# Five edits at once in a kernel of four mixer layers: score banks, angle order, half units, selection, products of ones

## The diff under test

Five edits are made together.

- Attention: the banks of `psum` that a turn uses are numbered from the bank of the unit that follows (`following`), and TensorE no longer waits at the end of a turn for the last head's low part. That wait is placed before a later unit or, in the second DSA turn (`chained`), before the first use of the output bank. In MLA the two value units of a pair lie next to each other.
- Start: on VectorE the range reduction of the rotary angles comes behind the first two latent chunks, on ScalarE the two sines too; two groups of small loads are issued apart.
- Recurrence: the halves of a projection unit that stand between a head's small products are cut at other places, and half of a unit is done one step earlier.
- Selection: the scalings of `r_square` and `r_col` go to ScalarE, the refinement of the query factors (`q_refine`) and the scaling of the keys to GpSimd, with another order of a few steps.
- Post-norms of the first block: TensorE multiplies ones by ones (128x128, float32) into `aux[2]`, 5 times before and 15 times after the sum of an MLP's post-norm, 19 times after that of a mixer's.

```diff
@@ TensorE helper, and its places @@
+        def keep_running(pe, n):
+            for _ in range(n):
+                pe.matmul(aux[2][:, 0:P], ones[:], ones[:], start=True, stop=True)
...
                 turns_from(pe, self.st.turns, block)
+                keep_running(pe, 5)
                 self.post.norm.sum(pe)
+                keep_running(pe, 15)
...
                 self.post.norm.sum(pe)
+                keep_running(pe, 19)
@@ class Attention @@
-                self.s_bank = [aux[0], aux[1], psum[2], psum[3]]
-                self.t_bank, self.o_bank = [aux[2], psum[0]], [aux[3], psum[1]]
+            def s_bank(self, s, i):
+                return aux[s % RING] if s % RING < 2 else psum[(self.following[i] + s % RING - 2) % RING]
+            def t_bank(self, t, i):
+                return psum[(self.following[i] + 2) % RING] if t % 2 else aux[2]
+            def o_bank(self, hh, i):
+                return psum[(self.following[i] + 3) % RING] if hh % 2 else aux[3]
...
-                        if b == 0 and hh >= 2:
+                        if b == 0 and (hh >= 2 or self.chained):
                             pe.wait_ge(*self.out_lo.at(hh - 2, i))
...
                             last.then_inc(self.out.sem, 1)
-                pe.wait_ge(*self.out_lo.at(self.heads - 1, i))
@@ MLA heads, TensorE @@
+                    if i and j == RING - 1:
+                        pe.wait_ge(*at_mla.out_lo.at(MLA_TURN - 1, i - 1))
...
-        V_AFTER = {5: 0, 7: 1, 12: 2, 13: 3}
+        V_AFTER = {5: 0, 6: 1, 12: 2, 13: 3}
+        V_UNIT = (4, 5, PAIR + 4, PAIR + 5)
@@ start, VectorE: these lines move from before the gains to behind take_c(1) @@
             step(dve.tensor_scalar(cycles, cycles, -ROUND, None, ALU.add))
-            for n, part in enumerate(TWO_PI):
-                step(dve.scalar_tensor_tensor(reduced, cycles, -part, reduced if n else angle, ALU.mult, ALU.add))
-            dve.tensor_scalar(reduced, reduced, 3.1415925, -3.1415925, ALU.min, ALU.max).then_inc(angle_ready.sem, 1)
-            dve.wait_ge(*angle_ready.at(0))
-            step(dve.tensor_scalar(cycles, reduced, np.pi / 2, -2 * np.pi, ALU.is_gt, ALU.mult))
-            step(dve.scalar_tensor_tensor(reduced_cos, cycles, np.pi / 2, reduced, ALU.add, ALU.add))
-            dve.tensor_scalar(reduced_cos, reduced_cos, 3.1415925, -3.1415925, ALU.min, ALU.max).then_inc(angle_ready.sem, 1)
@@ recurrence, TensorE @@
-            open_unit(pe, st_hg, 2, 1)
-            for k in range(DC // 2):
-                unit_chunk(pe, st_hg, 2, k, DC, a_hi, a_lo)
+            hg_chunks(2, 1, range(DC - 3))
             hg_inside(0)
+            hg_chunks(2, 1, range(DC - 3, DC - 2))
             hg_keys(0)
-            for k in range(DC // 2, DC):
-                unit_chunk(pe, st_hg, 2, k, DC, a_hi, a_lo)
+            hg_chunks(2, 1, range(DC - 2, DC))
...
             hg_units((0,), 2)
+            hg_chunks(1, 2, range(HG_EARLY))
...
-                hg_units((1,), i + 1)
+                hg_chunks(1, i + 1, range(HG_EARLY, DC))
@@ selection: GpSimd gets what VectorE had, behind its weight splits @@
+                            if st is st_dsa and j == Q0 + 4:
+                                key_scaled()
+                            if st is st_dsa and j == Q0 + DSA_HEADS - 1:
+                                q_refine(0)
+                            if st is st_dsa_o and j == RING - 2:
+                                q_refine(1)
...
+            act.wait_ge(*r_ready.at(2))
+            act.activation(r_square[:], r_square[:], ACT.Identity, bias=zero, scale=1.0 / DSA_LAT).then_inc(r_factors.sem, 1)
+            act.activation(r_col[:], r_col[:], ACT.Identity, bias=zero, scale=0.5).then_inc(r_factors.sem, 1)
...
-            dve.wait_ge(*r_ready.at(2))
-            dve.tensor_scalar(r_square[:], r_square[:], 1.0 / DSA_LAT, None, ALU.mult).then_inc(r_factors.sem, 1)
...
-                    if b == TB - 1 and n == rounds - 2:
-                        q_refine(0)
...
-                if b == 1:
-                    dve.wait_ge(*n_key.ready())
-                    dve.scalar_tensor_tensor(dsa_kT, dsa_cT, qk_gain[:], rstd, ALU.mult, ALU.mult).then_inc(key_ready.sem, 1)
...
-                if g:
-                    q_refine(g)
```

More of the change, by code:

```diff
@@ L72, in shape_tables @@
     tabs["small"] = np.stack([inv[np.arange(P) % (MLA_ROPE // 2)], np.where(half == 0, -1.0, 1.0),
-                              np.full(P, EPS), np.zeros(P), np.arange(P) < 64, np.arange(P) >= 64], 1).astype(f32)
+                              np.full(P, EPS), np.zeros(P), np.arange(P) < 64, np.arange(P) >= 64,
+                              np.full(P, 3.0)], 1).astype(f32)
     inv2 = (f32(1.0) / np.power(f32(ROPE_BASE), np.arange(0, RET_DK, 2, dtype=f32) / f32(RET_DK))).astype(f32)
@@ L86, in shape_tables @@
     return tabs, hg
-TABLE_WIDTH = {"ident": P, "ones": P, "ones_half": P, "causal": T, "admissible": T, "scan_keep": T, "small": 6,
+TABLE_WIDTH = {"ident": P, "ones": P, "ones_half": P, "causal": T, "admissible": T, "scan_keep": T, "small": 7,
                "ret_cos": T, "ret_sin": T, "ret_decay": RET_HEADS * T}
@@ L228, in program @@
         inv_freq, rope_sign, eps = (tab["small"][:, k:k + 1] for k in range(3))
-        zero, halves = tab["small"][:, 3:4], tab["small"][:, 4:6]
+        zero, halves, three = tab["small"][:, 3:4], tab["small"][:, 4:6], tab["small"][:, 6:7]
         lb = sb("lb", 8 * DC)
@@ L336, in program, with ukv_parts @@
         KVH = MLA_NOPE + MLA_V
+        ukv = kpn(mla_w_ukv[0])
+        def ukv_parts(a):
+            c = a * KVH
+            return [(0, KVH, ukv[:, :, c:c + KVH]), (KVH, MLA_V, ukv[:, :, c + KVH + MLA_NOPE:c + 2 * KVH]),
+                    (KVH + MLA_V, MLA_NOPE, ukv[:, :, c + KVH:c + KVH + MLA_NOPE])]
         st_mla = [stage(1, [
@@ L339, in program @@
                 Slab(MLA_Q // P, 3, lambda i, a=a: uq_parts(a)),
-                plain(mla_w_ukv[0], kc=MLA_KV // P, width=2 * KVH, col=lambda i, a=a: a * KVH))])
+                Slab(MLA_KV // P, 4, lambda i, a=a: ukv_parts(a)))])
             for t in range(0, MLA_HEADS, MLA_TURN)]
@@ L737, in program, with __init__ @@
         class Attention:
-            def __init__(self, heads, turns, scale, pr, pt, row_scale=None):
+            def __init__(self, heads, turns, scale, pr, pt, following, row_scale=None, chained=False):
                 self.heads, self.scale, self.pr, self.pt, self.row_scale = heads, scale, pr, pt, row_scale
+                self.following, self.chained = following, chained
                 self.n = n = heads * TB
@@ L765, in pe @@
                     if s < self.n:
-                        score(s, self.s_bank[s % RING], self.keys(s)).then_inc(self.scores.sem, 1)
+                        score(s, self.s_bank(s, i), self.keys(s)).then_inc(self.scores.sem, 1)
                     t = s - 3
@@ L771, in pe @@
                             k = slice(kb * P, kb * P + P)
-                            last = pe.transpose(self.t_bank[t % 2][:, k], self.pr[t % RING][:, k], ident[:])
+                            last = pe.transpose(self.t_bank(t, i)[:, k], self.pr[t % RING][:, k], ident[:])
                         last.then_inc(self.turned.sem, 1)
@@ L780, in pe @@
                         for kb in range(b + 1):
-                            last = pe.matmul(self.o_bank[hh % 2][:, b * P:b * P + P], values(hh, kb),
+                            last = pe.matmul(self.o_bank(hh, i)[:, b * P:b * P + P], values(hh, kb),
                                              self.pt[t % 2][:, kb * P:kb * P + P], start=kb == 0, stop=kb == b)
@@ L792, in dve @@
                         plain_wait(dve, s % RING)
-                        dve.tensor_tensor_reduce(self.pr[s % RING][:, 0:w], self.s_bank[s % RING][:, 0:w], bias(s), -self.scale,
+                        dve.tensor_tensor_reduce(self.pr[s % RING][:, 0:w], self.s_bank(s, i)[:, 0:w], bias(s), -self.scale,
                                                  -GONE, ALU.add, ALU.min, row_min[:, r]).then_inc(self.masked.sem, 1)
@@ L809, in dve @@
                         dve.wait_ge(*self.out_hi.at(hh, i))
-                        dve.tensor_tensor(out_lo(hh), self.o_bank[hh % 2][:], out_hi(hh).bitcast(F32),
+                        dve.tensor_tensor(out_lo(hh), self.o_bank(hh, i)[:], out_hi(hh).bitcast(F32),
                                           ALU.subtract).then_inc(self.out_lo.sem, 1)
@@ L818, in act @@
                         act.wait_ge(*self.turned.at(t, i))
-                        act.copy(self.pt[t % 2][:, 0:w], self.t_bank[t % 2][:, 0:w]).then_inc(self.turned_out.sem, 1)
+                        act.copy(self.pt[t % 2][:, 0:w], self.t_bank(t, i)[:, 0:w]).then_inc(self.turned_out.sem, 1)
                     if s < self.n:
@@ L829, in act @@
                         act.wait_ge(*self.out.at(hh, i))
-                        act.copy(out_hi(hh), self.o_bank[hh % 2][:]).then_inc(self.out_hi.sem, 1)
```

(94 more changed lines are left out.)

## The program it belongs to

```python
def first_block(...):
    for layer in range(DEPTH):                       # DEPTH = 2
        a = rms_norm(h, norm_gains[layer, 0])
        m = mla_mixer(...) if layer % N_MIXERS == 0 else hgrn2_mixer(...)
        h = h + rms_norm(m, norm_gains[layer, 1])    # post-norm of the mixer
        a = rms_norm(h, norm_gains[layer, 2])
        h = h + rms_norm(sq_relu_mlp(a, mlp_w1[layer], mlp_w2[layer]), norm_gains[layer, 3])

def dsa_mixer(...):                                  # per block of 128 queries
    rel = jax.nn.relu(jnp.einsum('bqhd,bsd->bqhs', qib, ki))
    score = jnp.where(admissible[None], jnp.einsum('bqhs,bqh->bqs', rel, wb), -jnp.inf)
    _, idx = lax.top_k(score, topk)                  # topk = 128
    logits = jnp.einsum('bqhd,bqkd->bqhk', qb, gather(k, idx))
    p = jax.nn.softmax(jnp.where(valid, logits, -jnp.inf), axis=-1)
    return jnp.einsum('bqhk,bqkd->bqhd', p, gather(c, idx))
```

## Where the time went without the edit

| | before |
|---|---|
| median of 3 runs | 2646.51 us (2645.14 to 2648.08) |
| the profiled execution | 2645.55 us, span 2643.7 us |
| TensorE matmul busy | 2568.2 us (97%), 11823 instructions |
| VectorE busy | 1103.6 us (42%) |
| ScalarE busy | 662.7 us (25%) |
| GpSimd busy | 1940.3 us (73%) |
| mean granted TensorE clock | 0.994 of full speed |
| chain that ended last | PE 90%, DVE 6%, issue 1%, ACT 1% |

### Its profile

The page is one execution under the profiler, slowest core; times in us unless marked ns, Lnnn a source line. Parts: engine busy times, 40 slices in busy tenths (PEclk is TensorE's granted clock), DMA queues, the critical chain, the costliest instruction groups (busy, mean ns, idle before and its releaser), DMA issues.

```text
span 2643.7 us, 32593 instructions
## 1 busy us (share of the span) xinstructions
PE 2568.2 (97%) x11823; PEld 2087.8 (79%) x11823; DVE 1103.6 (42%) x1907; ACT 662.7 (25%) x1110; POOL 1940.3 (73%) x1664
## 2 busy tenths in 40 slices
PE   6999999998999899999998999999999999999999
PEld 5777888887788688888776888888877877888887
DVE  6543311126777432112587352525441332643433
ACT  2443210014444321001356221203112022421111
POOL 5455888886666588888580888887967856888784
PEclk9999999999999999999999999999999999999999
DMA  5122233232222223333210233332212212333231
GB/s 155 53 72 64 83 105 99 95 95 64 80 63 80 64 80 96 97 99 98 72 55 26 80 96 96 96 96 94 98 64 95 79 63 80 96 96 100 92 108 68
DMA packets 285701, 224.26 MB, mean 85 GB/s; under 512 B 13363, under 2 KB 278556, under 8 KB 285468
## 3 DMA queue, kind: packets, MB, share of 16 engines
q1 hardware_dynamic: 285020, 222.44, 27.4%
q10 hardware_dynamic: 576, 0.40, 0.1%
HBM read 220.72 MB, written 2.10 MB: 84 GB/s over the span
## 4 chain that ended last, share of the span: by engine, by line
PE 90%; DVE 6%; issue 1%; ACT 1%; DVEq 1%; DMA 0%; POOL 0%; ACTq 0%
PE proj L611 26%; PE proj L613 26%; PE proj L612 26%; PE aux L2199 1%; DVE top L1753 1%; DVEq L1756 1%; PE proj L636 1%; PE proj L641 1%; PE proj L637 1%; PE aux L2003 1%; PE aux L2173 1%; PE aux L840 1%; PE proj L781 1%; PE aux L459 0%; DVE F L805 0%
## 5 line engine op out<-in xcount | busy, mean ns | idle before, releaser
L611 PE MATMUL proj<-a_hi,w_hi 128*128 128x512 f32 x1992 | 795.3, 399 | 1.4 <-DVE a_lo L810 1.4
L613 PE MATMUL proj<-a_hi,w_lo 128*128 128x512 f32 x1992 | 776.8, 390 | 0.0
L612 PE MATMUL proj<-a_lo,w_hi 128*128 128x512 f32 x1992 | 776.2, 390 | 0.0
L1230 POOL TENSOR_TENSOR w_hi<-raw,small 128x512 fp32r<-128x512 f32 x373 | 394.0, 1056 | 443.9 <-PE proj L613 345.9
L1237 POOL TENSOR_TENSOR w_hi<-raw,small 128x512 fp32r<-128x512 f32 (+2 forms) x449 | 487.2, 1085 | 192.4 <-PE proj L613 192.3
L1242 POOL TENSOR_TENSOR w_lo<-raw,w_hi 128x512 fp32r<-128x512 f32 (+2 forms) x449 | 593.2, 1321 | 6.0
L1241 POOL TENSOR_TENSOR w_lo<-raw,w_hi 128x512 fp32r<-128x512 f32 x372 | 484.5, 1302 | 29.2
L611 PE MATMUL proj<-g_hi,w_hi 128*128 128x512 f32 x1200 | 470.0, 392 | 3.7 <-DVE a_lo L810 1.4
L613 PE MATMUL proj<-g_hi,w_lo 128*128 128x512 f32 x1200 | 467.0, 389 | 0.0
L612 PE MATMUL proj<-g_lo,w_hi 128*128 128x512 f32 x1200 | 466.9, 389 | 0.0
L611 PEld LDWEIGHTS proj<-a_hi,w_hi 128*128 128x128 f32 x1992 | 374.7, 188 | 84.5 <-issue 5.3
(11 more groups left out here) (289 smaller groups left out, 2295.9 us busy)
## 6 DMA issues: line engine op xcount, KB each, us to landing
raw<-in_mlp_w SPq DMA_DIRECT2D x64, 1024.0 KB, 5.3
raw<-in_f_w_up SPq DMA_DIRECT2D x88, 512.0 KB, 4.8
raw<-in_b_w_in SPq DMA_DIRECT2D x24, 1024.0 KB, 5.1
raw<-in_hgrn_w_in SPq DMA_DIRECT2D x32, 512.0 KB, 4.9
raw<-in_f_w_down SPq DMA_DIRECT2D x16, 1024.0 KB, 4.9
raw<-in_b_w_out SPq DMA_DIRECT2D x8, 1024.0 KB, 5.0
raw<-in_f_w_down SPq DMA_DIRECT2D x8, 768.0 KB, 4.3
raw<-in_a_w_in SPq DMA_DIRECT2D x5, 1024.0 KB, 5.3
```

The source lines that it names most:

```text
L611: pe.matmul(psum[r][:], w_hi[r][:, w], xh, start=k == 0, stop=False)
L612: pe.matmul(psum[r][:], w_hi[r][:, w], xl, start=False, stop=False)
L613: last = pe.matmul(psum[r][:], w_lo[r][:, w], xh, start=False, stop=k == kc - 1)
L1230: first = pool.tensor_tensor(hi[:, 0:n], src[:, 0:n], nothing.to_broadcast([P, n, P]), ALU.subtract)
```

## A guess before measuring

TensorE, busy 97% of the span, was taken as the bound, with only idle time and reduced clock to win back; 6.5 + 5 + 5 + 8.5 + 1.5 = 26.5 us gave 2620 us, 8 times in 10 between 2610 and 2632 us.

## On the chip

New time over old: 0.9983, so close to no change.

| | before | after |
|---|---|---|
| median | 2647.56 us (20 runs) | 2642.70 us (2641.06 to 2649.90, 20 runs) |
| ratio, 95% interval | | 0.9983 (0.9976 to 0.9989) |
| the profiled execution | 2645.55 us, span 2643.7 us | 2644.38 us, span 2642.0 us |
| TensorE matmul busy | 2568.2 us (97%) | 2589.3 us (98%), 11979 instructions |
| mean granted TensorE clock | 0.994 | 0.992 |

The kernel became 4.9 us faster, where 26.5 us were forecast. The profiled execution of after is one of the slower ones of its twenty, so the two traces differ by 1.7 us only.

A forecast was written before the change was run, and what follows sets the result against it.

The forecast's parts named there:

- half units moved in the recurrent heads: Recurrent heads: moving half units of projection work was to gain 1.5 us.
- The strongest way to a slower kernel: Post-norm products overrun waits without keeping the clock, GpSimd's refinements hold sparse scores and splits longer: 2655 us.
- The start: Kernel start: range reduction of the rotary angles moved behind the first input chunks on VectorE gives back 6.5 us.
- The attention turns: After four attention turns: banks not colliding with the next stage spare TensorE waits of 1.3 us each, 5 us.
- The selection: Sparse attention, first score's 7.6 us wait: scalings and refinements leaving VectorE's chain, second refinement gone too, give 5 us.
- The post-norms' clock: Four post-norm waits, 18.5 us, remain; products of ones fill them and return clock: 3.4 us at the third, 8.5 us together.

## Review

### Why the prediction was wrong

The prediction summed five gains to 26.5 us, 2620 us. Measured were 2642.7 us against 2647.6 us, ratio 0.9983 (0.9976 to 0.9989), 4.9 us faster.

**The step that failed: half units moved in the recurrent heads, +1.5 us.** They cost about 19 us, and this is the main cause of the measured outcome: with this one edit taken back and the four others left in, the kernel took 2623.4 us, and this one edit alone on the kernel before made it 20.0 us slower (2666.4 against 2646.4 us). The prediction gave this term without a row or a reason; it spoke only of TensorE's idle time as what can be won, and did not ask which chain over the other engines runs beside TensorE's work in a head. That chain starts with the norm sum and ends, 7.9 us later, at the copies that the outer products need; before, TensorE had 8.1 us of its own work in it, so it was covered with next to no margin. The edit did 2.7 us of this work ahead of the sum. TensorE then waited 2.5 us in each of six heads (14.9 us in all), and behind each wait its clock was granted at the lower level (0.95 over a head of 34.21 us, 1.00 before), another 1.6 us. Both sizes were shown: with products of ones in the wait the head took 32.65 us at full clock, and with the norm sum put ahead of the early half unit it took 30.13 us, the kernel 2622.5 us. In that order the early half unit gained nothing in a head either: without it a head took 30.11 us. Only the other part of the edit, the new cuts in the first head, gained something, 1.05 us from the second post-norm's norm sum to the outer products (24.01 us without it, 22.96 us with it). The trace of before could have told of the loss: there the second copy ended 0.1 us before the outer products began.

The Trainium skill, "TensorE: Matmul & The Clock Gate", section "HAM oscillation — how this bites in real kernels", describes a kernel whose wait in every tile drops the clock each time anew, so that the cost is paid once a tile. By that the trace agrees: in the changed kernel it was paid once a head. (The waits there are for data and of some 3 to 5 us by the page, those here of 2.5 us.)

**The strongest way to a slower kernel**, as the prediction named it, was that the products of ones overrun their waits and that GpSimd delays the refined factors. Neither happened. The trace has no wait of the sparse attention for GpSimd, and the products ended 0.6 to 1.5 us before the projection's inputs came at all four post-norms.

**The start, 6.5 us: right.** TensorE's last transposition of the input, and with it the first projection, came at 21.43 instead of 28.28 us, 6.9 us. On top, only the first two products of its first projection took some 0.4 us and not the first eight, which is 1.2 us more. That is luck of this trace and no gain of the change: in four other traces with the new start between three and ten products took over 0.3 us.

**The attention turns, 5 us for four: right in kind, too small in MLA.** Between that transposition and the first post-norm the changed kernel gained another 8.8 us, of which 1.2 us are those first products. TensorE's idle time in the stretch from 115 to 210 us fell from 4.7 to 0.1 us, where two times 1.3 us were counted. The rest was not isolated by a run: other waits there, 1.5 and 1.4 us in total for two of ScalarE's copies, went away with it. In the sparse attention the two waits behind the turns, 1.4 us each before, are gone as forecast.

**The selection, 5 us, with two sparse turns of 1.3 us: somewhat too large.** The wait fell from 7.6 to 2.5 us; it is that of the transposition of the first attention weights behind the selection and not that of the first score, as the prediction had it. From the norm sum behind the fourth post-norm to this transposition 3.2 us were gained (from -2.7 to 0.5), and by retention's first output product another 1.2 us, 4.4 us for a forecast of 7.6. VectorE's selection, from its first to its last `max`, took 64.0 us where it had taken 68.3 us, but it started 0.7 us later behind that sum: TensorE's clock was 0.89 over the 31.4 us ahead of it, where it had been 0.94. With the recurrence edit taken back it was 0.94 there, and 4.6 us were gained up to the transposition.

**The post-norms' clock, 8.5 us: mis-sized.** Two kernels with the recurrence edit taken back, one with the products and one without, are compared here. With the products the clock was full between a post-norm and the norm sum that follows, as forecast, at three of four; at the third it was 0.95 over 32.6 us, for 0.85 over 33.0 us without them. But the time that came back in these stretches was 1.6, 0.8, 0.4 and 1.8 us, 4.6 us together. The prediction priced the whole stretch at the lower clock (3.4 us at the third). Behind a post-norm TensorE is fed chunk by chunk by VectorE, and there a slow TensorE mostly used time in which it would have waited: at the third, with the products, it waited 2.0 us for a chunk's low part, a wait of 0.7 us before. And 3.2 us went again in two other places, where the clock was 0.96 and 0.94 with the products and full without them, so that 1.4 us were left up to the sparse attention. The median times differ by 1.8 us, by the ratios to the kernel before by 4.0 us, with intervals that overlap. So the products were worth well under the 8.5 us in this pair of traces; how much on the mean of many executions is open.

The four gains of the prediction without the half units sum to 25 us, and those four edits together gained 23.0 us (2646.4 to 2623.4 us). Two were too small and two too large, so that the close sum is partly luck; the fifth had the wrong sign.

### What to carry to other kernels

Before moving work ahead of an instruction that starts a chain on other engines, measure that chain from its start to the point where its result is needed, and count the work that the busy engine has in between. Where the two are nearly equal (8.1 us of work over a chain of 7.9 us here) there is no idle time to see, and yet work taken out of the stretch turns into a wait, here 2.5 us of wait for 2.7 us of work; to do work early, start the chain first and put the work behind it. A reduced clock is worth only what TensorE alone holds up: look at who feeds it in the same stretch, and compare the traces beyond that stretch too, since another stretch of lower clock can take the gain back.

### What the runs showed of the hardware

In the changed kernel each of six waits of 2.4 to 2.5 us was followed by a granted clock at its lower level (1.2 GHz) for a part of the head, 0.95 on the mean of 34.21 us. With nine matmuls of ones in the wait, which left 0.5 us of idle time, the clock stayed at 1.00 (2.4 GHz) in these heads. But the wait alone does not decide it: with the recurrence edit alone on the kernel before, six waits of 1.9 to 2.4 us were followed by the lower level in four heads, and two heads kept 1.00. And the clock fell without such a wait: between the last head and the third post-norm it was 0.96 over 45.64 us in a trace in which TensorE's longest wait there was 0.8 us.

One matmul of 128x128 ones in float32 takes about 0.23 us at full clock (38 recorded passes, 19 products, in 4.40 us), and 19 of them held the clock over the first post-norm's wait of 5.0 us: 1.00 over 17 us around it, for 0.90 before.
